# Experts of a mixture: ScalarE's program written out with SiLU, and one VectorE multiplication per block

**Trace summary.** One profiled execution on the slowest core, in us unless ns is written; L12 is line 12 of the kernel. 1 busy time (PEld: TensorE's weight loads), 2 busy tenths in 40 slices (PEclk: granted clock), 3 DMA queues, 4 the chain that ended last, 5 costly groups with the idle time before them and its releaser, 6 DMA issues. The chain is left out here.

```text
span 2171.6 us, 30097 instructions
## 1 busy us (share of the span) xinstructions
PE 1996.3 (92%) x9598; PEld 1666.8 (77%) x9599; DVE 1547.3 (71%) x2138; ACT 806.8 (37%) x1110; POOL 1028.9 (47%) x686
## 2 busy tenths in 40 slices
PE   6999999999999999999999998999749999999970
PEld 6998888878788878788878787888637887777760
DVE  5997856996856997756997743555556668768764
ACT  4222343213343213342212242222145657658554
POOL 3445454435454435454435456333255655555540
PEclk9999999999999999999999999999869999999995
DMA  6323335323335323334323336446357879879968
GB/s 196 96 83 102 91 97 172 100 77 96 96 91 175 98 76 96 100 89 134 97 77 96 100 97 211 147 149 219 116 154 221 225 209 299 266 223 324 285 163 325
DMA packets 364636, 329.36 MB, mean 152 GB/s; under 512 B 22676, under 2 KB 330032, under 8 KB 364544
## 3 DMA queue, kind: packets, MB, share of 16 engines
q1 hardware_dynamic: 337616, 276.15, 39.9%
q0 software_dynamic: 17760, 34.43, 7.0%
q10 hardware_dynamic: 9168, 17.55, 2.1%
HBM read 286.34 MB, written 62.16 MB: 160 GB/s over the span
## 5 line engine op out<-in xcount | busy, mean ns | idle before, releaser
L520 POOL TENSOR_TENSOR w_lo<-raw,w_hi 128x1024 fp32r<-128x1024 f32 (+1 forms) x240 | 619.4, 2582 | 682.4 <-ACT w_hi L386 682.4
L173 PE MATMUL ps_mix<-h_hi,w_hi 128*128 128x512 f32 (+1 forms) x1696 | 630.5, 372 | 3.0 <-DVE h_lo L553 1.6
L174 PE MATMUL ps_mix<-h_lo,w_hi 128*128 128x512 f32 (+1 forms) x1696 | 627.0, 370 | 0.0
L175 PE MATMUL ps_mix<-h_hi,w_lo 128*128 128x512 f32 (+1 forms) x1696 | 626.9, 370 | 0.0
L571 DVE SCALAR_TENSOR_TENSOR acc<-u,conv_taps,acc 128x512 f32<-128x512 f32 x480 | 527.0, 1138 | 1.3
L173 PEld LDWEIGHTS ps_mix<-h_hi,w_hi 128*128 128x128 f32 x1696 | 319.5, 188 | 59.1 <-issue 3.8
L174 PEld LDWEIGHTS ps_mix<-h_lo,w_hi 128*128 128x128 f32 x1696 | 319.5, 188 | 55.0 <-issue 1.9
L175 PEld LDWEIGHTS ps_mix<-h_hi,w_lo 128*128 128x128 f32 x1696 | 319.5, 188 | 53.8
L386 ACT CAST w_hi<-raw 128x1024 fp32r<-128x1024 f32 (+1 forms) x241 | 242.0, 1005 | 259.5 <-PE ps_mix L175 257.6
L173 PE MATMUL ps_moe<-w_hi,xg_hi 128*128 128x512 f32 x392 | 161.0, 411 | 24.4 <-DVE xg_lo L1670 14.2
L1617 DVE TENSOR_TENSOR w_lo<-w_raw,w_hi 128x1024 fp32r<-128x1024 f32 x128 | 150.9, 1220 | 40.4 <-ACT w_hi L1562 39.2
(11 more groups left out here) (255 smaller groups left out, 3041.7 us busy)
## 6 DMA issues: line engine op xcount, KB each, us to landing
raw<-in_w_in SPq DMA_DIRECT2D x192, 512.0 KB, 3.8
w_raw<-in_w SPq DMA_DIRECT2D x128, 512.0 KB, 6.8
wd_raw<-in_w SPq DMA_DIRECT2D x32, 1024.0 KB, 8.6
raw<-in_w_sc_out SPq DMA_DIRECT2D x32, 256.0 KB, 2.9
raw<-in_w_conv_out SPq DMA_DIRECT2D x16, 512.0 KB, 3.4
merged<-m ACTq DMA_DIRECT2D x4, 2048.0 KB, 12.8
raw<-merged SPq DMA_DIRECT2D x16, 512.0 KB, 5.0
xt<-in_x SPq DMA_DIRECT2D x16, 512.0 KB, 5.9
```

Of the source, the lines that this page charges most:

```text
L173: pe.matmul(out, w_hi, x_hi, start=start, stop=False)
L174: pe.matmul(out, w_hi, x_lo, start=False, stop=False)
L175: return pe.matmul(out, w_lo, x_hi, start=False, stop=stop)
L520: pool.tensor_tensor(w_lo[s][:, 0:ks, :], raw[s][:, 0:ks, :], w_hi[s][:, 0:ks, :].bitcast(F32), ALU.subtract).then_inc(lo_made, 1)
```

**Old kernel.**

- time, median of 3: 2173.67 us
- profiled execution, its time: 2173.45 us
- its span: 2171.6 us
- PE busy in the span: 1996.3 us (92%)
- DVE busy: 1547.3 us (71%)
- ACT busy: 806.8 us (37%)
- stretch of the expert blocks: 1612 to 2105 us
- DMA share in that stretch: 0.83

**Computes.**

```python
def run_block(args):          # 128 tokens of one expert
    tok, e = args
    xb = hf[tok]
    return (jax.nn.silu(xb @ w1[e]) * (xb @ w3[e])) @ w2[e]

out = lax.map(run_block, (buf_tok.reshape(n_blocks, DISPATCH_BLOCK), block_e))
out = out.reshape(P, D) * buf_w[:, None].astype(out.dtype)
y = jax.ops.segment_sum(out, buf_tok, num_segments=T)
```

**Patch.** ScalarE walks all 32 experts in written-out code (the inner loop over further blocks stays); the other engines keep their loops. The gate's activation is Silu in place of Sigmoid, a Silu on a one-column tile stands once ahead of the experts in place of a Sigmoid in each expert, and VectorE's multiplication of the gate by its own input, with its semaphore, is gone.

```diff
-        def blocks(eng, body):
-
+        def blocks(eng, body, unrolled=False):
...
+            if unrolled:
+                for pair in range(NE // 2):
+                    experts_of(pair)
+                return
             with eng.Fori(0, NE // 2 - 1) as pair:
                 experts_of(pair)
             experts_of(NE // 2 - 1)
...
-            elif not isinstance(pair, int):
+            elif not isinstance(pair, int) or pair + 1 < NE // 2:
                 split(0, pair + 1, *parts)
...
             def body(b, p, pair, new):
                 if new:
-
-                    act.activation(warm[:, 1:2], warm[:, 0:1], ACT.Sigmoid)
                     for_next(split_13, p, pair)
                 act.wait_ge(up_done, b + (1 + CREDIT))
-                act.activation(sig[:, :], ps[:, 4, 0:DE], ACT.Sigmoid).then_inc(sig_done, 1)
+                act.activation(sig[:, :], ps[:, 4, 0:DE], ACT.Silu).then_inc(sig_done, 1)
...
             act.wait_ge(plan, N_PLAN)
+            act.activation(warm[:, 1:2], warm[:, 0:1], ACT.Silu)
             x_high(0)
-            blocks(act, body)
+
+            blocks(act, body, unrolled=True)
...
                 dve.wait_ge(sig_done, b + 1)
-                dve.tensor_tensor(sig[:, :], ps[:, 4, 0:DE], sig[:, :], ALU.mult).then_inc(hid_step, 1)
-                dve.wait_ge(hid_step, b + 1)
                 dve.tensor_tensor(hid[:, :], ps[:, 4, DE:2 * DE], sig[:, :], ALU.mult).then_inc(hid_ready, 1)
```

More of the change, by code:

```diff
@@ L1416, in experts @@
         wts_stored, w_gathered = sem("wts_stored"), sem("w_gathered")
-        up_done, sig_done, hid_step, hid_ready, hid_turned, hid_hi_done, hid_read = map(sem, (
-            "up_done", "sig_done", "hid_step", "hid_ready", "hid_turned", "hid_hi_done", "hid_read"))
+        up_done, sig_done, hid_ready, hid_turned, hid_hi_done, hid_read = map(sem, (
+            "up_done", "sig_done", "hid_ready", "hid_turned", "hid_hi_done", "hid_read"))
         down_done, y_read_act, y_read_dve, place_set, y_stored, y_free = map(sem, (
```

**Forecast.** TensorE was taken to bound the experts' stretch, busy 468.8 of 493 us, leaving at most about 24 us. Two thirds of 19.5 us of its idle time, 13 us, would return, giving 2161 us, range 2151 to 2171.

**After the run.** About level: a run takes 0.27% less time than it did.

The changed kernel takes 2167.12 us (median of 17 runs, 2162.2 to 2172.76) against 2173.19 us for the kernel before (17 runs, 2166.33 to 2177.63): a ratio of 0.9973 with a 95% interval of 0.9963 to 0.9982, some 6 us faster where 13 were forecast. Single runs of the same kernel lie up to 11 us apart.

The account below looks back on a forecast made before the run.

Parts of the forecast that it names:

- the two savings: In the experts: VectorE's multiplications, 20.6 us, and ScalarE's table loads and warm-ups, 18.0 and 6.3 us, go; 13 us return.
- nearly leave the path: In an expert's first block VectorE needs 10.1 us instead of 10.6, beside about 10 us for TensorE.
- where the change acts: Between 1612 and 2105 us, where the experts run; TensorE is busy there for 468.8 of 493 us.
- what goes away: One 421 ns VectorE multiplication for each of 49 blocks; on ScalarE 14 table loads of 1283 ns, 31 warm-ups of 205 ns.
- Silu costs what Sigmoid costs: ScalarE's gate activation: Silu should take what Sigmoid takes, 0.38 us.
- The strongest way to be slower: ScalarE's written-out program fetched anew for each expert: 1 us stall each, 32 us, time about 2192 us; slower 0.06.
- two thirds of 19.5 us: TensorE's idle time ended by xg_lo (11.7 us), w_lo (5.8) and hid (2.0); two thirds return, 13 us.
- the comparison of paces: First block of an expert: VectorE 10.6 us, 10.1 after, against TensorE's about 10 (36 matmuls of 0.23, ten transposes).
- the prediction's bound of 24 us: In the experts' stretch, nothing done on ScalarE or VectorE can bring more than about 24 us.

**Why the prediction was right in its direction and twice too large.**

**The outcome and its main cause.** The kernel went from 2173.2 to 2167.1 us (ratio 0.9973, 0.9963 to 0.9982), where 2161 us and a gain of 13 us were forecast. The gain is less than half of the forecast, and the main cause is that the forecast priced the two savings too high: it let VectorE, at 10.1 us per first block, nearly leave the path, but TensorE's own pace is 9.38 us per block. With GpSimd's step shortened by leaving out its gather of the routing weights, the change was worth 8.7 us by the ratios (0.9920 of before with it, 0.9960 without; 2155.75 and 2163.80 us), still 4 us short of 13. The second cause is GpSimd, which gathers each block's rows and adds the outputs back. It needs 9.5 to 9.9 us per block for its own chain of small copies, waits on itself and indirect transfers, and could not follow the faster engines. Leaving out that one gather, some 3 us per block, took the changed kernel from 2167.12 to 2155.75 us; with as much local GpSimd work in its place and no transfer, the time was back at 2171.76 us. GpSimd's share of the 7 us that are missing is at most about 3 us (the change was worth 6 us with the step whole and 8.7 with it shortened), and as the intervals of the two ratios overlap, that share is shown by the waits in the profiles and not by the times.

**Right: where the change acts and what goes away.** The prediction said that TensorE bounds the stretch, and that 14 table loads of 1283 ns, 31 warm-ups and one 421 ns multiplication per block disappear. All did. ScalarE's busy time in the stretch fell from 306.1 to 286.8 us, VectorE's from 362.0 to 344.1. The Trainium skill, "ScalarE: Activation LUTs", section "What ACT_TABLE_LOAD costs", has 1283 ns for the load itself, and the trace agrees; it adds a drain that brings a switch to 2.66 us, while here a block with a load was 1.65 us longer (11.03 against 9.38 us) and the block behind it caught up 0.83 us of that (8.55).

**Right: Silu costs what Sigmoid costs.** It took 384 ns against 380.

**Right: written-out code does not stall ScalarE.** The strongest way to be slower was held to be 1 us of fetching per expert. The waits of ScalarE ahead of the casts of the weights for which the profile shows no cause are 6.2 us in the whole stretch, with a longest of 1.5 us; before, 7.4 us stood ahead of the table loads and 2.8 ahead of the warm-ups.

**Wrong: that two thirds of 19.5 us of TensorE's idle time return.** The 19.5 us were the waits of TensorE for what VectorE makes: the rest parts of the gathered rows (xg_lo) and of the weights (w_lo), and the hidden rows (hid). Of these 8.5 us returned, and 1.5 more of the 4.4 us beside them that had no visible cause: 10.0 us of 23.9, less than half. The step that failed is the comparison of paces. It set 10.1 us for VectorE in a first block (10.6 before) beside "about 10" for TensorE and concluded that VectorE nearly leaves the path. But 36 matmuls of 0.23 us are 8.3 us and the ten transposes add about 1.1: a block that nothing holds up takes TensorE 9.38 us. So where experts of one block follow each other VectorE and ScalarE's casts are still the limit: with GpSimd's step shortened such blocks go at 10.6 and 10.1 us in turn, against 12.1 and 9.4 with the table loads. That is 0.4 us per block. Of the 15.1 us that TensorE is still idle there, 11.9 are waits for w_lo and xg_lo. VectorE's wait for the casts, 37.4 us, fell only to 29.3. Measured with GpSimd's step shortened, the loads are worth about 5.4 us and the multiplication 3.3, the second not clear of zero.

**Wrong: GpSimd was left out of the sum.** The prediction asked which wait ends last in the kernel before, found VectorE and ScalarE, and did not ask what the next engine's pace is. It was 9.5 us in a step that no other engine held up, and 9.9 on average over such steps, no shorter than TensorE's 9.38. In the changed kernel the gathers' lead over their use fell from 11 us to 5.3 us by the middle of the stretch, less than the 6.6 us that a gather took to land; then TensorE waited 6.7 us for gathered rows (0 before), and ScalarE read the outputs 12.5 us late in sum (0.1 before) because GpSimd had not yet released the buffer. (For the changed kernel the release is inferred, as its profile names the gather of the routing weights; with local work in that gather's place the profile names GpSimd's signal, for 79.3 us.) The 6.7 us took back two thirds of the 10.0 us by which TensorE's other waits had shrunk. The multiplication alone is enough for this: with it gone and the table loads kept, TensorE waited 5.4 us for gathered rows.

**Not in the forecast, and not shown: that the two halves need each other.** With only ScalarE's part (its program written out, Sigmoid kept) the kernel took 0.9997 of before (0.9982 to 1.0013), with only VectorE's (Silu and one multiplication, the loop kept) 0.9989 (0.9976 to 1.0001), with both 0.9973. The intervals leave room for a plain sum, so an interaction is not shown.

**What stays open.** Part of the measured gain may be TensorE's clock rather than the removed work. The profile before has four drops to 1.2 GHz in the stretch, each costing 1.6 us, and the profile after has one; the timed runs point the same way, with a mean granted clock of 0.9664 after and 0.9648 in 29 runs of the kernel before. One drop takes 0.15 off the clock of a block of 11.08 us, which is 0.0008 of the mean over the kernel, and costs 1.6 us, so by an estimate from these numbers about 3 of the 6 us may be the clock; in the profiled pair TensorE's idle time fell by 3.3 us and its busy time, which the prediction's bound of 24 us took as fixed, by 5.8. No experiment separated the two. Nor was it settled why leaving out GpSimd's gather of the routing weights speeds up the kernel before by 8.7 us, although its trace has no wait for GpSimd; in the traces that difference is mostly four clock drops that are gone.

**What to carry to other kernels.**

Before you price a saving from the waits of the bottleneck, write down the pace of every engine per block, its waits on itself included, and not its busy share. Here 0.6 us in TensorE's pace decided whether VectorE leaves the path, and GpSimd, busy only 56% of the stretch, was the next limit, because its chain of 9.5 us holds 2.7 us of waiting for its own copies. Look also at how the lead of a prefetch develops along the stage; a lead that shrinks from block to block announces a wait that no total shows yet. The Trainium skill, "GPSIMD Engine Reference", section "8. Key points", calls GpSimd the only option for indirect gathers; no run here issued one from another engine. If it is, it is GpSimd's chain that must be shortened: leaving one of its three gathers and scatters out was worth 8.7 to 11.5 us here, more than the change studied.

**What the runs showed of the hardware.**

- A GpSimd instruction that waits for the copy just ahead of it on the same engine starts 0.85 to 0.97 us after it. A copy of 128 integers takes 0.17 to 1.7 us in the same program.
- An indirect transfer keeps GpSimd 1.17 us on average for 128 single words, 1.20 us for 128 rows, 1.68 us for 128 rows with an addition.
- In the kernel before TensorE's clock fell to 1.2 GHz behind idle gaps of 1.56 to 1.70 us, but not behind each: one block with a gap of 1.62 us ran at 2.4 GHz throughout (9.41 us), another with 1.65 us at 0.85 of full speed on average (11.08 us). The profiles of the eight kernels of this case, one execution each, have between none and four drops, most of them at 1.6 us each. Four make 6 us, as much as the change is worth.
- A table load stood in each of the 15 rounds of ScalarE's outer loop, though inside the loop ScalarE runs only Sigmoid and copies; with the program written out a single load, ahead of the first expert, is left.
